# Four small edits to a fused gMLP and FFN layer: early load layout, product order in the first two panels, warm-up count, output waits

**Profile.** The page is one execution under the profiler, slowest core; times in us unless marked ns, Lnnn a source line. Parts: engine busy times, 40 slices in busy tenths (PEclk is TensorE's granted clock), DMA queues, the critical chain, the costliest instruction groups (busy, mean ns, idle before and its releaser), DMA issues.

```text
span 375.9 us, 6385 instructions; the slowest of 8 cores (375.0 to 375.9 us)
## 1 busy us (share of the span) xinstructions
PE 367.5 (98%) x2526; PEld 342.4 (91%) x2526; DVE 265.7 (71%) x403; ACT 215.1 (57%) x348; POOL 37.5 (10%) x52
## 2 busy tenths in 40 slices
PE   7999999999999999999999999999999999999994
PEld 6788888899999999999999999999999998888882
DVE  2694469689676687555799999988888887455321
ACT  4862795786544544535476668666566655434413
POOL 0002103210221230101231000000000000000001
PEclk9999999999999999999999999999999999999999
DMA  7999333346667424655454556555555554454302
GB/s 163 336 311 259 149 112 112 112 169 195 189 145 201 143 83 168 207 188 188 155 184 147 169 174 214 203 195 189 195 177 175 183 197 175 168 202 174 129 0 112
DMA packets 19326, 65.29 MB, mean 174 GB/s; under 512 B 2272, under 2 KB 3424, under 8 KB 19168
## 3 DMA queue, kind: packets, MB, share of 16 engines
q1 hardware_dynamic: 19152, 64.87, 52.2%
q10 hardware_dynamic: 144, 0.01, 0.0%
HBM read 63.82 MB, written 1.05 MB: 173 GB/s over the span
## 4 chain that ended last, share of the span: by engine, by line
PE 95%; DMA 2%; issue 1%; DVE 0%; ACT 0%; SPq 0%; POOLq 0%; POOL 0%; ACTq 0%
PE ps L745 91%; DMA w_raw<-weights 2%; PE ps L793 2%; PE ps L794 1%; PE ps L920 0%; PE ps L769 0%; PE ps L775 0%; DVE scratch L691 0%; DVE w_lo L557 0%; ACT w_hi L345 0%; POOLq L69 0%; POOL r_out L698 0%; ACT scratch L388 0%; SPq L269 0%; SPq L262 0%
## 5 line engine op out<-in xcount | busy, mean ns | idle before, releaser
L447 DVE TENSOR_TENSOR w_lo<-w_raw,w_hi 128x1024 fp32r<-128x1024 f32 x112 | 139.1, 1243 | 71.1 <-ACT w_hi L301 70.4
L301 ACT ACTIVATE w_hi<-w_raw 128x1024 fp32r<-128x1024 f32 x112 | 118.0, 1055 | 98.6 <-PE ps L745 97.1
L745 PE MATMUL ps<-operand_a,w_hi 128*128 128x258 f32 x768 | 138.5, 282 | 0.2 <-ACT scratch L388 0.2
L745 PEld LDWEIGHTS ps<-operand_a,w_hi 128*128 128x128 f32 x768 | 119.0, 189 | 0.4 <-ACT scratch L388 0.4
L745 PE MATMUL ps<-operand_a,w_lo 128*128 128x258 f32 x384 | 108.8, 283 | 0.0
L745 PE MATMUL ps<-operand_b,w_hi 128*128 128x258 f32 x448 | 82.3, 285 | 0.0
L745 PEld LDWEIGHTS ps<-operand_a,w_lo 128*128 128x128 f32 x384 | 72.5, 189 | 0.0
L745 PEld LDWEIGHTS ps<-operand_b,w_hi 128*128 128x128 f32 x448 | 69.3, 189 | 0.1
L745 PE MATMUL ps<-operand_b,w_lo 128*128 128x258 f32 x224 | 63.2, 282 | 0.0
L745 PE MATMUL ps<-w_hi,operand_a 128*128 128x512 f32 x186 | 59.1, 396 | 1.3 <-DVE w_lo L557 1.3
L745 PE MATMUL ps<-w_hi,operand_c 128*128 128x512 f32 x176 | 55.7, 395 | 0.0
(11 more groups left out here) (88 smaller groups left out, 295.7 us busy)
## 6 DMA issues: line engine op xcount, KB each, us to landing
w_raw<-weights SPq DMA_DIRECT2D x112, 512.0 KB, 4.4
x<-x_t SPq DMA_DIRECT2D x8, 192.0 KB, 7.7
w_raw<-weights SPq DMA_DIRECT2D x4, 256.0 KB, 7.0
row<-v_bias SPq DMA_DIRECT2D x1, 1024.0 KB, 9.1
out<-scratch SPq DMA_DIRECT2D x4, 256.0 KB, 2.5
b_s<-gate_bias SPq DMA_DIRECT2D x1, 520.0 KB, 12.1
row<-out_gain SPq DMA_DIRECT2D x1, 512.0 KB, 8.2
ws<-gate_w SPq DMA_DIRECT2D x1, 256.0 KB, 8.9
```

Of the source, the lines that this page charges most:

```text
L301: nc.scalar.activation(w_hi[:, p % SPLIT, :], w_raw[:, p % RAW, :], ACT.Copy).then_inc(w_hi_ready, 1)
L447: nc.vector.tensor_tensor(w_lo[:, p % SPLIT, :], w_raw[:, p % RAW, :], w_hi[:, p % SPLIT, :].bitcast(f32), ALU.subtract).then_inc(w_ready, 1)
L745: mm = nc.tensor.matmul(out_ap, left[l], right[r], start=first and n == 0, stop=last and n == 2)
```

**Old kernel.**

| What | Value |
|---|---|
| time, median of 3 | 377.88 us |
| the profiled execution: time, span | 377.58 us, 375.9 us |
| TensorE busy | 367.5 us (98%), granted clock 0.998 |
| VectorE, ScalarE, GpSimd busy | 265.7, 215.1, 37.5 us |
| the chain that ended last | PE 95%, DMA 2%, issue 1% |
| DMA rate, 0 to 6 and 6 to 8 us | 124 and 185 GB/s (busy share 0.70 and 0.93) |
| DMA rate, 10 to 30 us | 285 to 375 GB/s (busy share 0.93 to 1.04) |

**Computes.**

```python
h = rms_norm(x, a_norm_g)
u, v = jnp.split(jax.nn.gelu(h @ w_in + b_in), 2, axis=-1)
v = rms_norm(v, a_v_norm_g).reshape(bsz, s // 128, 128, 4, 512)
v = jnp.einsum('gts,bcsgd->bctgd', tril(w_s), v) + b_s.T[:, :, None]
x = x + (u * v.reshape(bsz, s, 2048)) @ w_out
z = causal_dwconv(rms_norm(x, ffn_norm_g) @ w_up, conv_w) + conv_b
g, val = jnp.split(z, 2, axis=-1)
x = x + (jax.nn.silu(g) * val) @ w_down
return rms_norm(x, final_norm_g)
```

**Modification.** It stores x as eight contiguous blocks, panels 0 and 1 as two contiguous half blocks each, and the two gains needed first as an array of their own; the on-chip tiles stay as they are. In steps 0 and 1, for both blocks, it issues three high-by-high products, then x-low by w-high, then x-high by w-low, each behind its own wait. It runs 10 warm-ups instead of 11. The first sum into an output bank waits for the GELU, or the mix drain, that last used that bank.

```diff
-    WARM_UP = 11
+    WARM_UP = 10
...
-                sp.dma_start(x[:, k, :], x_t[:, k, :]).then_inc(x_loaded[k], 16)
+                sp.dma_start(x[:, k, :], x_t[k]).then_inc(x_loaded[k], 16)
...
-                    sp.dma_start(w_raw[:, p, 0:COLS], weights[p, :, 0:COLS]).then_inc(first_loaded[p], 16)
-                    sp.dma_start(w_raw[:, p, COLS:PANEL], weights[p, :, COLS:PANEL]).then_inc(w_loaded[p], 16)
+                    halves = weights[p].rearrange("q n -> (q n)").rearrange("(h q n) -> h q n", h=2, q=P)
+                    sp.dma_start(w_raw[:, p, 0:COLS], halves[0]).then_inc(first_loaded[p], 16)
+                    sp.dma_start(w_raw[:, p, COLS:PANEL], halves[1]).then_inc(w_loaded[p], 16)
...
-            act.dma_start(par[:, 0:2 * KT], params[:, 0:2 * KT]).then_inc(gains_loaded, 16)
+            act.dma_start(par[:, 0:2 * KT], scales).then_inc(gains_loaded, 16)
...
+            def v_first(k, f):
+
+                x_parts = [parts(xg, k, slice(c * P, (c + 1) * P)) for c in range(CH)]
+                w_parts = weight_cols(k, f)
+                pe.wait_ge(xg_hi_ready, k + 1)
+                pe.wait_ge((first_hi_ready, w_hi_ready)[f], k + 1)
+                for n, (l, r) in enumerate(((0, 0), (1, 0), (0, 1))):
+                    if n == 1:
+                        pe.wait_ge(xg_ready, k + 1)
+                    if n == 2:
+                        pe.wait_ge((first_ready, w_ready)[f], k + 1)
+                    for c in range(CH):
+                        mm = nc.tensor.matmul(ps[:, v_bank(f, c), :], x_parts[c][l], w_parts[r],
+                                              start=k == 0 and n == 0, stop=False)
+                return mm
...
             for k in range(KT):
                 for f in range(2):
-                    if k == 0 and f == 0:
+                    if k < HALVED:
+                        mm = v_first(k, f)
                         continue
-                    if k < HALVED and f == 0:
-                        pe.wait_ge(first_ready, k + 1)
-                    else:
-                        pe.wait_ge(w_ready, k + 1)
+                    pe.wait_ge(w_ready, k + 1)
                     pe.wait_ge(xg_ready, k + 1)
                     mm = v_step(k, f, k, f)
...
                     if O_BANKS[m] in U_BANKS:
-                        pe.wait_ge(u_gelu, AT)
+                        pe.wait_ge(u_gelu, AT - len(U_BANKS) + m + 1)
                     else:
-                        pe.wait_ge(mix_drained, AT)
+                        pe.wait_ge(mix_drained, AT - 1 + (m - len(U_BANKS)) // 2)
...
+    for p in range(2):
+        weights[p] = weights[p].reshape(P, 2, 512).transpose(1, 0, 2).reshape(P, PANEL)
...
-            "x_t": np.ascontiguousarray(rows.T.reshape(kt, P, tokens + P).transpose(1, 0, 2)),
+            "x_t": np.ascontiguousarray(rows.T.reshape(kt, P, tokens + P)),
```

More of the change, by code:

```diff
@@ L20, with program @@
 PANEL = 1024
-def program(nc, x_t, weights, params, gate_bias, gate_w, v_bias, out_gain, out):
+def program(nc, x_t, weights, scales, params, gate_bias, gate_w, v_bias, out_gain, out):
     f32 = mybir.dt.float32
@@ L27, in program @@
     ALU = mybir.AluOpType
-    KT = x_t.shape[1]
+    KT = x_t.shape[0]
     D = KT * P
@@ L41, in program @@
     Q = KT // 2
-    UP = params.shape[1] - 2 * KT - 2 * AT - 1
+    UP = params.shape[1] - 2 * AT - 1
     UP = UP // (CONV_TAPS + 1)
@@ L117, in program @@
         ws_split = sb("ws_split", [P, 2, GROUPS, 2 * BOTH], f32r)
-        par = sb("par", [P, params.shape[1]])
+        par = sb("par", [P, 2 * KT + params.shape[1]])
         g_mix, g_ffn = par[:, 0:KT], par[:, KT:2 * KT]
@@ L276, in _ @@
                 if p == RAW - 1:
-                    sp.dma_start(par[:, 2 * KT:], params[:, 2 * KT:]).then_inc(par_loaded, 16)
+                    sp.dma_start(par[:, 2 * KT:], params).then_inc(par_loaded, 16)
                 if p == 2 * RAW:
@@ L979 @@
     conv = conv.reshape(CONV_TAPS + 1, 2, ft, P).transpose(3, 0, 2, 1).reshape(P, -1)
-    small = [by_feature(a["a_norm_g"][0]), by_feature(a["ffn_norm_g"][0]), by_feature(a["a_b_in"][0, :aw]),
-             by_feature(a["a_v_norm_g"][0]), conv]
+    scales = np.ascontiguousarray(np.concatenate([by_feature(a["a_norm_g"][0]), by_feature(a["ffn_norm_g"][0])], axis=1))
+    small = [by_feature(a["a_b_in"][0, :aw]), by_feature(a["a_v_norm_g"][0]), conv]
     gate_w = np.ascontiguousarray(a["a_w_s"][0].transpose(2, 0, 1))
@@ L993 @@
         maps.append({
-            "x_t": np.ascontiguousarray(rows.T.reshape(kt, P, tokens + P).transpose(1, 0, 2)),
-            "weights": weights,
+            "x_t": np.ascontiguousarray(rows.T.reshape(kt, P, tokens + P)),
+            "weights": weights, "scales": scales,
             "params": np.ascontiguousarray(np.concatenate(small + [past], axis=1)),
```

**Effect.** Slower: a run takes 4.2% more time than it did.

The kernel after takes 393.8 us at the median, the kernel before 377.8 us in the two lower of its four times (the others are 394.89 and 406.60 us); the ratio is 1.042 (95% interval 1.038 to 1.047), slower. The cores of the profiled execution (393.76 us) show that this is no matter of gaps.

A forecast was written before the change was run, and what follows sets the result against it. TensorE was taken to bound the kernel, busy for 367.5 of 375.9 us; gains of 0.7 + 0.35 + 0.4, about 1.5 us, gave 376.4 us, 8 times in 10 between 375.0 and 377.5 us.

The forecast's parts named there:

- product order: Steps 0 and 1: high-by-high products cover the making of panel 0's low part, closing TensorE's stop from 8.05 us; 0.7 us won.
- output wait: Between the last mix and the first output product, at 131 us: the new condition was met long before; about 0.35 us won.
- load layout: Early loads: reads without gaps may land panels 0 and 1 earlier; 0.4 us won, the least certain term.
- late landing of the early blocks: Kernel start: contiguous blocks, read by all eight cores at once, land 1.5 to 2 us later than strided ones; about 378.5 us.
- Warm-up: Kernel start: first product begins near 5.3 us, but TensorE waits for the same landing at 7.96 us; nothing won by itself.
- the shift reaches the end: From the start onward: TensorE has no other gap before 131 us, so the shift was expected to last to the end.

**Why the prediction was wrong in the measured time, and where it was right.**

The measured slowdown has one main cause: the granted clock of pairs of cores. In the profiled execution it fell from 1.0 to 0.81 on six of eight cores near 12.5 us and came back near 173 us. Those cores needed 391.2 to 392.0 us, the two that kept their clock 374.4 us, and since the time is that of the slowest core, the kernel took 393.8 us. It is no effect of a gap, a wait or a load: on the slowest core TensorE was busy without a break through the whole stretch, and from 20 to 30 us it ran 39 products where a core at full clock ran 45.

**The step that failed is TensorE's clock, a term that the forecast's sum put at nothing without a reason.** The forecast added up 0.7 us for the product order, 0.35 us for the output wait and 0.4 us for the load layout, all at full clock, as the profiled execution before showed it (0.996 to 0.999 on all eight cores). The slowest case that it named was a late landing of the early blocks, 378.5 us. Instead of nothing, the fall of the clock cost each core that it reached about 17.5 us. A time of 394.89 us stood among the three of the kernel before, and the forecast did not ask what made it. In later executions the kernel before showed what such a time is: 394.24 us with two cores at a mean clock of 0.92, 413 to 421 us with four.

**The change is neither needed for the fall nor enough for it.** On one chip the kernel after fell in 4 of 10 executions and the kernel before in 3 of 14; on another the kernel after held in all 6 and the kernel before in all 46. Where the first comparison was made, the kernel after fell in all 6 listed executions, and two of the four times of the kernel before are as long as a fallen one. An unbroken start of TensorE isn't what brings it on. In the profiled execution core 0 had no gap and kept 1.0, core 4 had none and fell, and core 7 fell with a gap of 0.27 us. With a pause put back near 8 us (0.65 to 1.89 us on the eight cores of an execution whose clock held) the kernel still fell in 3 of 12 executions, beside the unpaused kernel that fell in none of 6. Whether the change makes the fall somewhat likelier is open. Summed over the chips it is 10 of 22 executions against 5 of 64, two of these 5 by their times alone, and kernels with a part of the change undone or alone fell in 4 of 56; but most executions of the kernel before were on the chip that seldom falls, and on each chip alone the counts are too few. What sets it off was not found.

The Trainium skill, in "TensorE: Matmul & The Clock Gate" (section Seeing it yourself), tells of a peak-current limiter that takes a whole die to 13/16 of the clock when three of its cores run dense matmuls, and holds it while the load lasts. The level agrees, 0.81 here. The reach and the duration do not: here cores 2 and 3 fell with cores 0 and 1 of the same die at full clock, the clock came back near 173 us in the middle of a stretch of the same 128x258 products, and in most executions of these kernels all eight cores kept 0.99 or more. The measurement decides.

**The sum of the gaps was right where the clock holds, though not by its terms.** Forecast 376.4 us; where the clock held, the unchanged kernel after took 376.43 us against 377.76 us of the kernel before beside it (ratio 0.9955, 0.9939 to 0.9971), and on another chip 0.9965. That the total agrees so closely is partly luck, since two terms missed in opposite directions:

- High-by-high products first, forecast 0.7 us: with this order alone in the kernel before 377.41 us, 0.3 us won, and the interval touches none. The forecast took the landing of panel 0's second half on one core as fixed. It varies from execution to execution, and on the slowest core with the order alone TensorE still stood 1.57 us, now for the high part: the product order helps only as far as the data are there. What the order is worth with the new layout was not measured by itself; the pause put back into the kernel after, which is not the old order but similar, cost 1.0 us (377.46 against 376.43 us).
- Layout, forecast 0.4 us: putting the old layout back into the kernel after costs 0.8 us (377.22 against 376.43 us). Measured this way it is the larger term. It makes the latest landing earlier, as the table below shows. In each of the three profiled executions with the old layout the slowest core was the one that took the second half of panel 0 up last (at 7.98, 8.34 and 8.46 us).
- Warm-up, forecast nothing: with eleven again 376.54 and 376.59 us; nothing, as forecast, but not on every core by the way forecast. The forecast was that TensorE waits for the landing of panel 0's second half anyway. On core 7 of the profiled execution whose clock held, the first six products took 2.44 us against 1.62 to 1.72 us on the other cores, and the second block began at 8.37 us although its high part was ready at 7.25 + 0.63 = 7.88 us. The trace's record of the full clock begins there only at 7.14 us, on the others at 4.65 to 5.57 us.
- Output wait, forecast 0.35 us: about 0.25 us. From the last mix before the projection to the last mix behind its first sum it takes 134.93 - 130.44 = 4.49 us instead of 135.82 - 131.08 = 4.74 us on core 7, and the other cores agree. The wait ahead of the first sum is gone, but the last mix then starts only at 134.25 us, when VectorE has drained an earlier one (133.71 + 0.49 = 134.20 us).
- That the shift reaches the end, since TensorE has no other gap before 131 us: not quite. With the first panels earlier, the two slowest cores of that execution waited 0.46 and 0.72 us near 15.2 us for the low part of panel 2, which the change leaves alone. On them that panel was taken up at 12.88 and 12.79 us, on the others at 11.53 to 11.88 us. Waits of 0.20 to 0.39 us at the same place also stood on five cores with the order alone.

One profiled execution of each kernel:

| ScalarE begins on, earliest to latest core | before | order alone, old layout | after (clock held) |
|---|---|---|---|
| second half of panel 0 | 5.81 to 7.98 us | 5.57 to 8.34 us | 6.37 to 7.31 us |
| first half of panel 1 | 8.86 to 10.33 us | 8.65 to 10.67 us | 7.83 to 8.77 us |

**What to carry to other kernels.**

Look at the granted clock of every core before explaining a difference of some per cent: where TensorE does the same products in more busy time, and neighbours differ while the program is the same, the time was not lost in a gap. Time both kernels on the same chip and count executions on each side by whether the clock held; executions with a fallen clock set against two without made a gain of 0.4% look like a loss of 4%. Where all cores wait for the same first data, look at the latest landing over the cores: with the old layout a better order of the products could not make up for it (0.3 us won of the 0.7 us forecast), and once the first panels came earlier, the next panel's landing held the slowest cores.

**What the runs showed of the hardware.**

The clock fell by pairs of neighbouring cores (0 and 1, 2 and 3, 4 and 5, 6 and 7): in all 17 fallen executions that list their cores, both cores of a pair fell alike, in some executions one pair, in one all four. In the profiled execution it went to 0.81 and back once, in the first half of the kernel, under unbroken work of TensorE on the slowest core, and in each pair both cores stayed low equally long (159.5, 161.4 and 160.7 us).

At 0.81 the work took less than 1 / 0.81 = 1.23 times as long. Core 7 lost 392.0 - 374.4 = 17.6 us in the 160.7 us at that clock, so this work took 160.7 / 143.1 = 1.12 times as long; from 20 to 30 us its products began 262 ns apart at the median against 232 ns on core 0, 1.13 times. In one execution of the kernel with the pause put back, four cores at a mean clock of 0.81 to 0.82 took 416.0 to 420.4 us beside four at full clock with 375.2 to 375.5 us, 1.11 to 1.12 times. So part of the time doesn't follow the granted clock; which part is not shown.

Storing the first blocks without gaps left the number of packets unchanged (19326 on both pages). With the old layout put back into the kernel after, the latest core began on the first half of panel 1 at 10.41 us, with the new one at 8.77 us.
